# First projection of block one, layer 0: from three column chunks in turn to two halves of the contraction

**Profiler page.** The page is one execution under the profiler, slowest core; times in us unless marked ns, Lnnn a source line. Parts: engine busy times, 40 slices in busy tenths (PEclk is TensorE's granted clock), DMA queues, the critical chain, the costliest instruction groups (busy, mean ns, idle before and its releaser), DMA issues.

```text
span 1665.5 us, 25170 instructions
## 1 busy us (share of the span) xinstructions
PE 1632.2 (98%) x9480; PEld 1368.3 (82%) x9480; DVE 1248.8 (75%) x1640; ACT 982.0 (59%) x1348; POOL 88.0 (5%) x105
## 2 busy tenths in 40 slices
PE   8999999999999999999999999999999999999998
PEld 5867888877777888899988888899988787887876
DVE  3876988877778565568676666568588988899887
ACT  4675544466754445546655445546657777677774
POOL 2150000004200000000000000000000000000000
PEclk9999999999999999999999999999999999999999
DMA  9747788845548555644365555544348999999994
GB/s 344 248 183 270 253 293 289 268 157 172 209 161 293 180 199 177 200 152 152 102 202 179 200 180 198 177 152 149 118 152 285 344 346 333 338 323 343 345 336 163
DMA packets 263287, 381.58 MB, mean 229 GB/s; under 512 B 8299, under 2 KB 197025, under 8 KB 263186
## 3 DMA queue, kind: packets, MB, share of 16 engines
q1 hardware_dynamic: 261520, 377.26, 67.9%
q0 software_dynamic: 1104, 1.76, 0.4%
q10 hardware_dynamic: 562, 1.18, 0.2%
HBM read 379.12 MB, written 1.05 MB: 228 GB/s over the span
## 4 chain that ended last, share of the span: by engine, by line
PE 82%; DVE 9%; ACT 4%; DMA 1%; issue 1%; POOL 1%; ACTq 0%; DVEq 0%
PE bank L2257 56%; PE bank L2305 10%; PE bank L2307 5%; DVE w_low L1306 4%; PE bank L2353 3%; ACT w_high L678 3%; DVE mod_sums L1424 1%; DMA raw<-in_w_in_dram 1%; PE bank L2851 1%; PE bank L2401 1%; PE bank L2601 1%; DVE turned L1387 1%; PE bank L2629 1%; DMA x<-in_x_dram 1%; DVE h_high_and_low L1376 0%
## 5 line engine op out<-in xcount | busy, mean ns | idle before, releaser
L1306 DVE TENSOR_TENSOR w_low<-raw,w_high 128x2048 fp32r<-128x2048 f32 (+3 forms) x314 | 687.1, 2192 | 175.8 <-ACT w_high L678 174.1
L678 ACT ACTIVATE w_high<-raw 128x2048 fp32r<-128x2048 f32 (+2 forms) x334 | 596.5, 1792 | 181.7 <-PE bank L2257 178.8
L2257 PE MATMUL bank<-w_high,h_high_and_low 128*128 128x512 f32 (+2 forms) x1536 | 484.5, 386 | 7.0 <-DVE w_low L1306 6.2
L2257 PEld LDWEIGHTS bank<-w_high,h_high_and_low 128*128 128x128 f32 x1536 | 285.4, 188 | 69.6 <-DVE w_low L1306 12.2
L2257 PE MATMUL bank<-w_low,h_high_and_low 128*128 128x512 f32 (+2 forms) x768 | 291.5, 380 | 0.0
L2305 PE MATMUL bank<-h_high_and_low,w_high 128*128 128x512 f32 x864 | 221.0, 394 | 2.9 <-DVE turned L2002 1.4
L2257 PE MATMUL bank<-w_high,act_high 128*128 128x512 f32 x544 | 213.5, 392 | 2.8 <-DVE act_low L1760 2.1
L2257 PE MATMUL bank<-w_low,act_high 128*128 128x512 f32 x544 | 211.5, 389 | 0.0
L2257 PE MATMUL bank<-w_high,act_low 128*128 128x512 f32 x544 | 211.2, 388 | 0.0
L2305 PEld LDWEIGHTS bank<-h_high_and_low,w_high 128*128 128x128 f32 x864 | 155.7, 188 | 34.0 <-issue 5.1
L2257 PEld LDWEIGHTS bank<-w_low,h_high_and_low 128*128 128x128 f32 x768 | 144.7, 188 | 24.1
(11 more groups left out here) (350 smaller groups left out, 1772.2 us busy)
## 6 DMA issues: line engine op xcount, KB each, us to landing
raw<-in_w_gu_exp_dram SPq DMA_DIRECT2D x160, 512.0 KB, 5.6
raw<-in_w_in_dram SPq DMA_DIRECT2D x52, 1024.0 KB, 5.3
raw<-in_w_mod_dram SPq DMA_DIRECT2D x48, 1024.0 KB, 5.4
raw<-in_w_dn_exp_dram SPq DMA_DIRECT2D x40, 1024.0 KB, 6.5
raw<-in_w_mlp_in_dram SPq DMA_DIRECT2D x32, 1024.0 KB, 5.5
raw<-in_w_mlp_out_dram SPq DMA_DIRECT2D x32, 1024.0 KB, 5.0
raw<-in_w_gu_dense_dram SPq DMA_DIRECT2D x22, 1024.0 KB, 5.1
raw<-in_w_out_dram SPq DMA_DIRECT2D x16, 1024.0 KB, 5.2
```

The lines of the kernel that those rows point to most:

```text
L678: return nc.scalar.activation(dst, src, ACT.Copy, scale=scale)
L1306: V.tensor_tensor(wlo[w % SPLIT][:, 0:n], raw[raw_of(w) % RAW][:, 0:n], whi[w % SPLIT][:, 0:n].bitcast(F32), ALU.subtract).then_inc(raw_us ...
L2257: ins = T.matmul(out, lhsT, rhs, start=start and i == 0, stop=stop and i == len(pairs) - 1)
```

**Old kernel.**

| | us |
|---|---|
| median of three runs | 1666.01 (1665.6 to 1668.48) |
| the profiled execution, its time | 1667.36 |
| the profiled execution, its span | 1665.5 |
| TensorE busy in it | 1632.2 (98% of the span) |
| VectorE busy | 1248.8 (75%) |
| ScalarE busy | 982.0 (59%) |
| GpSimd busy | 88.0 (5%) |

**Task.**

```python
mod = silu(c) @ w_mod[l] + b_mod[l]              # w_mod: 1024 x 6144
sh1, sc1, gt1, sh2, sc2, gt2 = jnp.split(mod, 6, axis=-1)
h = rms_norm(x, g_norm_mix[l]) * (1.0 + sc1[:, None]) + sh1[:, None]
proj = h @ w_in[l]                               # w_in: 1024 x 1952
q_d, k_d, v_d, cq, ckv, k_rope = jnp.split(proj, cuts, axis=-1)   # 512, 512, 512, 256, 128, 32 columns
q_d = rms_norm(q_d.reshape(B, S, 8, 64), g_q_dil[l]); k_d = rms_norm(...)      # per head
o_dil = dilated_attention(q_d, k_d, v_d, positions, slopes)
# the latents cq, ckv (and the rotated key k_rope):
q = rms_norm(cq, g_cq) @ w_q_up                  # 256 x 768
kv = rms_norm(ckv, g_ckv) @ w_kv_up              # 128 x 1024
q_rot, k_rot = rope(rms_norm(q[..., 64:], g_qr), pos), rope(rms_norm(k_rope, g_kr), pos)
o_mla = softmax((q_nope @ k_nope + q_rot @ k_rot) * scale) @ v
x = x + gt1 * (concat([o_dil, o_mla]) @ w_out[l])
```

**Modification.** What it does, part by part:

1. **Order of the transfers.** The quarters of `w_mod` come behind w-1, w0, w1 and w2 instead of w-1, w-1, w0 and w1, and the six pieces of the projection come as halves: w0, w1, w2 are blocks 0 to 3 of the three chunks, w3, w4, w5 are blocks 4 to 7.
2. **TensorE** multiplies the first halves of all three chunks between the quarters of `w_mod` (`chunk(c, half, rows)`), then the second halves: of chunk 0, then w4, then w5 for the first 128 tokens, then the turned latents, then w5 for the last 128 tokens. The fillers of line 2368 between them are gone; one filler of line 2481 is added. The dilated queries' banks are now 2 and 3, the keys' 0 and 1, the latents are turned into banks 6 and 7. `turn_positions` comes in the middle of the first halves.
3. **ScalarE** splits w0 before it spreads the first inverse roots, copies the turned blocks 4 to 7 of `x` out of banks 2 and 3 (two copies of 128x512, `xt_out_a`), so that the banks are free, and splits w3, w4 and w5 before it stores chunk 0. Then come the split of w6, the store of chunk 1, the split of w7, `latents_high`, `dilated_squares(0)`, the store of chunk 2, the guess, and Sin with its two table loads, which stood between the split of w5 and the store of chunk 1 before.
4. **VectorE** does positions and angles within the first norm, and w7's low part before `dilated_sums`.
5. The half-wise split of w2 is gone; the counts of its two semaphores shift by one where the experts use them too, and so do those of `xt_out_a`. Layer 1 keeps its order.

```diff
-    after = {(0, 0): [-1, -1, 0, 1], (0, 1): [-1, -1, 0, 1], (0, 4): [W_IN_LAST + 1] * 4}
+    after = {(0, 0): [-1, 0, 1, 2], (0, 1): [-1, 0, 1, 2], (0, 4): [W_IN_LAST + 1] * 4}
...
+    QK_BANKS, LATENT_BANKS = ((2, 0), (6, 4)), ((6, 7), (0, 1))
...
+            split_to(0)
+            store_rs(0)
             store_rows(0, 0, 1)
-            store_rs(0)
             high_pair(0)
+            act.wait_ge(h_turned, 4)
+            for b in range(2, 4):
+                ins = copy(hf1[:, 512 * b:512 * b + 512], psum[b][:, :])
+            ins.then_inc(xt_out_a, 1)
             store_rows(0, 1, 1)
-            split_to(0)
+            split_to(1)
             high_pair(1)
             store_rows(0, 0, 2)
             store_rows(0, 1, 2)
-            split_to(1)
+            split_to(2)
+            store_rows(0, 0, 3)
             high_pair(2)
-            store_rows(0, 0, 3)
             store_rows(0, 1, 3)
-            split_half(2, 0)
+            split_to(3)
             high_pair(3)
...
-            split_to(w + 2)
-            split_to(w + 3)
-            act.wait_ge(used, w + 2)
+            split_to(w + (3 if l else 5))
+            act.wait_ge(used, w + 2 if l else 4)
             store_product(4, 1536, W_IN - 1536)
...
             if l == 0:
+                split_to(6)
+                act.wait_ge(used, 5)
+                store_product(QK_BANKS[0][0], 0, 512)
+                split_to(7)
+                latents_high()
+                act.wait_ge(proj_out, 2)
+                dilated_squares(0)
+                act.wait_ge(used, 6)
+                store_product(QK_BANKS[0][1], 512, 512)
+                rsqrt_guess(16)
                 act.wait_ge(setup_v, SETUP_TRIG)
                 nc.scalar.activation(trig[:, :, :, :], trig[:, :, :, :], ACT.Sin).then_inc(setup_a, 1)
                 load_ln_exp()
...
             act.wait_ge(proj_out, 4 * l + 3)
             dilated_squares(1)
...
+            scaled_pair(0)
+            rest_to(0)
+            low_pair_of(0)
+            scaled_pair(1)
+            low_pair_of(1)
+            rest_to(1)
+            store_vectors()
+            store_positions()
+            rest_to(2)
+            scaled_pair(2)
+            low_pair_of(2)
+            angles()
+            rest_to(3)
+            scaled_pair(3)
+            low_pair_of(3)
...
-        keep_busy(2, 5, 0)
...
+        chunk(0, 0, (0, 1))
+        chunk(0, 0, (2, 3))
+        pe.wait_ge(loaded, 16 * N_LOADS)
+        T.transpose(psum[0][:, 0:N_ROWS], stage, ident).then_inc(setup_t, 1)
+        multiply_first(4)
+        pe.wait_ge(xt_out_a, 1)
+        chunk(1, 0, (0,))
+        turn_positions()
+        multiply_first(5)
+        reduce_first(4)
+        chunk(1, 0, (1, 2))
+        reduce_first(5)
+        chunk(1, 0, (3,))
+        multiply_first(6)
+        pe.wait_ge(setup_v, SETUP_TRIG - 1)
+        chunk(2, 0, (0,))
+        multiply_first(7)
+        chunk(2, 0, (1,))
+        reduce_first(6)
+        chunk(2, 0, (2,))
+        reduce_first(7)
+        chunk(2, 0, (3,))
+        chunk(0, 1, range(4))
...
+                natural(4, 4, 512, [psum[q_bank + t] for t in range(TT)], False, True)
+                natural(5, 4, 512, [psum[k_bank + t] for t in range(TT)], False, True, tiles=[0])
+                turn_latents()
+                natural(5, 4, 512, [psum[k_bank + t] for t in range(TT)], False, True, tiles=[1])
             pe.wait_ge(lat_low, l + 1)
```

More of the change, by code:

```diff
@@ L477, in load_behind, with load_natural @@
                 load(MOD_PLACE[l, s, q], rows_of_k(a["w_mod"][l])[:, 4 * (q % 2):4 * (q % 2) + 4, c0:c0 + 512])
[L478 to L483, removed]
+        def load_natural(w, w0, chunks, halves_first=False):
+            parts = [(half, chunk) for half in range(2) for chunk in chunks] if halves_first \
+                else [(half, chunk) for chunk in chunks for half in range(2)]
+            for half, (c0, n) in parts:
+                load(raw_of(w0), rows_of_k(w)[:, 4 * half:4 * half + 4, c0:c0 + n])
+                load_behind(w0)
+                w0 += 1
         def take(w, b, k):
@@ L488, in _ @@
             w = l * L1
-            load_natural(a["w_in"][l], w, [(1536, W_IN - 1536), (0, 512), (512, 512)])
+            load_natural(a["w_in"][l], w, [(1536, W_IN - 1536), (0, 512), (512, 512)], l == 0)
             w += 6
@@ L844, in _, with dilated_squares, latents_high @@
             rsqrt_guess(6)
-            split_to(w + 5)
-            if l == 0:
+            def dilated_squares(i):
+                square_job([(square[:, 512 * t:512 * t + 512], nat[:, t, 512 * i:512 * i + 512], None) for t in range(TT)])
+            def latents_high():
+                act.wait_ge(lat_float, l + 1)
+                copy(lathi, latent).then_inc(lat_high, 1)
+            if l == 0:
+                split_to(6)
[8 more added lines that the diff above has]
+                rsqrt_guess(16)
                 act.wait_ge(setup_v, SETUP_TRIG)
@@ L849, in _ @@
                 load_ln_exp()
[L850 to L862, removed]
+            else:
+                split_to(w + 5)
+                act.wait_ge(used, w + 4)
+                store_product(QK_BANKS[1][0], 0, 512)
+                act.wait_ge(proj_out, 4 * l + 2)
+                dilated_squares(0)
+                latents_high()
+                split_to(w + 6)
+                rsqrt_guess(16)
+                split_to(w + 7)
+                act.wait_ge(used, w + 6)
+                store_product(QK_BANKS[1][1], 512, 512)
             act.wait_ge(proj_out, 4 * l + 3)
@@ L1307, in rest, with rest_half @@
                             ALU.subtract).then_inc(raw_used, 1)
-        def rest_half(w, half, count, it, per, n=D):
+        def rest_half(w, half, count, it, per):
             if isinstance(it, int):
@@ L1383, in scaled_block @@
                     .then_inc(h_float, 1)
+                return
+            if n == 0 and k >= 4:
+                dve.wait_ge(xt_out_a, 1)
+                V.scalar_tensor_tensor(f, f, scale(k), rs_row, ALU.mult, ALU.mult).then_inc(h_float, 1)
                 return
@@ L1535, in first_norm, with scaled_pair @@
             norm_rows()
-            for q in range(4):
+            def scaled_pair(q):
                 store_first(q)
@@ L2486, in _, with chunk @@
         reduce_first(3)
[L2487 to L2492 removed]
+        def chunk(c, half, rows):
+            bank, n = ((4, W_IN - 1536), (QK_BANKS[0][0], 512), (QK_BANKS[0][1], 512))[c]
+            wh, wl = piece(3 * half + c)
             for k in rows:
                 pe.wait_ge(h_low, 4 * half + k + 1)
[L2495 to L2496 removed]
+                for t in range(TT):
+                    cols = slice(k * n, (k + 1) * n)
                     hs, ls = hhi[:, 4 * half + k, P * t:P * t + P], hlo[:, 4 * half + k, P * t:P * t + P]
[L2498 removed]
+                    ins = passes(psum[bank + t][:, 0:n], [(hs, wh[:, cols]), (hs, wl[:, cols]), (ls, wh[:, cols])],
                                  half == k == 0, half == 1 and k == 3)
[L2500 to L2518 removed]
+            if rows[-1] == 3:
+                ins.then_inc(used, 1)
         def turn_positions():
```

123 lines of the change are left out of this document (40 added, 83 removed).

**Predicted.** It took transfers to bound the start to about 41 us, TensorE to 68, then a ScalarE and VectorE chain. TensorE's 3.4 us gain is lost to uncovered Sin, leaving 1.2 us later: 1666.0 + 1.2 = 1667.2, range 1663.8 to 1670.0.

**Outcome.** New time over old: 1.0017, so close to no change.

| | before | after |
|---|---|---|
| median, us | 1666.4 (1665.42 to 1672.62, 17 runs) | 1670.34 (1667.98 to 1671.94, 17 runs) |
| ratio | | 1.0017 (95% interval 1.0009 to 1.0025) |
| the profiled execution: time, span | 1667.36, 1665.5 | 1667.98, 1666.0 |
| TensorE busy | 1632.2 | 1631.5 |

The ratio makes it 2.8 us (1.5 to 4.2) slower, 1668.8 on the median of 1666.01 shown first; the plain quotient of the two medians is 1.0024, also in the interval. The profiled execution of the changed kernel is the shortest of its 17, so its span says little.

A forecast was written before the change was run, and what follows sets the result against it.

The forecast's parts named there:

- the 0.2% named as the bound: About what a measurement of this kernel can tell from no change: 0.2%, or 3.3 us.
- The start: TensorE to the end of chunk 0: first half ends at 29.1, the whole chunk at 52.3 us.
- The rival of a late weight piece: In the first half, w1 lands late, at 26.5 us, delaying everything after by 2.1 to 2.5: 1669.5; chance 0.16.
- the sum of products: TensorE's work added up: chunk 0 ends at 52.3, w4 and half of w5 at 60.7, turned latents at 61.3 us.
- The up-projection: TensorE starts it at 64.4 us against 67.82 before, 3.4 us ahead, and ends it at 71.3.
- The added wait: Uncovered loads and Sin on ScalarE, 2.8 us from 67.5; squares at 70.3, TensorE idle 71.3 to 75.8, 1.2 us later.
- the latents' chain: From turned latents at 61.3: VectorE's gains 1.26, ScalarE's high part 0.83, VectorE's low part 0.95, ready at 64.3 us.
- The clock: Rival: TensorE's clock falls to 1.2 GHz in the 4.4 us gap at 71.3, 1.5 us more: 1668.7; chance 0.11.
- the likeliest case: The forecast itself: 1667.2 us, with its own range 1665 to 1669; chance 0.60.
- The table drain: Rival: each ScalarE table switch adds a drain of 1.38 us, 2.8 more than the forecast: 1670.0; chance 0.04.
- TensorE's gain carries through: Rival: ScalarE's chain is not last, loads and Sin find cover, all 3.4 us arrive: 1662.6; chance 0.09.
- Not given back later: The 1.2 us shift stays behind the start, as TensorE is busy 98% of the span.

The follow-up runs named there:

- the second trace: The changed kernel profiled again with no edit; 1670.34 us, ratio 1.0017.
- the doubled Sin: Changed kernel with a second Sin of one number and its table loads right behind the first; 1673.17 us, ratio 1.0039.
- that chain shortened in two more places: Changed kernel with Sin early, VectorE's first dilated sums ahead of w7's low part, and latents turned in the middle of w5's first-half products; 1665.55 us, ratio 0.9991.
- Sin early: Changed kernel with Sin and its two table loads moved behind the split of w3, into a ScalarE wait of 2.83 us; 1667.67 us, ratio 1.0002.
- the filled kernel: Changed kernel with the last three up-projection products repeated six times in TensorE's gap before turn_dilated(0); 1668.27 us, ratio 1.0009.
- the sums first: Changed kernel with Sin early, and VectorE making the first dilated sums ahead of w7's low part; 1665.62 us, ratio 0.9990.
- the kernel before with Sin late: Kernel before the change, with Sin and its loads moved behind the first dilated guess; 1666.95 us, ratio 1.0008.

**Why the prediction was right, and where its sum was too small.**

It forecast no change that a measurement can tell, 1.2 us slower; measured are 2.8 slower by the ratio. 1668.8 lies in the range 1663.8 to 1670.0; the median of the changed kernel's own 17 runs, 1670.34, lies just above it. 0.17% is below the 0.2% named as the bound, but the interval excludes zero: it is a small loss.

*The start.* The first half of chunk 0 ends at 29.12 (24.42 + 4.70 in the chain), predicted 29.1. ScalarE stores chunk 0 from 52.77, predicted 52.3 for its last product. w4's low part is ready at 52.79, predicted 52.5. The turned latents start at 61.14, predicted 60.7. The rival of a late weight piece did not happen; the sum of products was 0.4 us short (0.1 in the second trace, where the latents start at 60.78). That 29.1 came out so well is partly luck: the prediction built it on the landing and the split of w1, but TensorE gets there without a wait, in 24 products from 24.42, and w1's split, begun at 23.64, was in time.

*The up-projection* was predicted at 64.4 and started at 65.19, behind a stall of 0.49 that the sum had not: the way from the turned latents to `lat_low` takes 4.0 us instead of 3.6 (the six products 0.86 with what follows them, where 0.6 was taken, and 0.1 more at the hand-overs).

*The added wait*, the core of the prediction, came as described: loads and Sin bare behind the guess, predicted at 67.5, measured at 68.25, and 2.86 us instead of 2.8. The squares were predicted 1.2 us later than before and came 1.97 later: of the 0.8 more, 0.44 are TensorE's sum and 0.4 the latents' chain. In the second trace they come 1.61 later. **The mis-sized term is this one**: 70.3 is a long sum, 1.1% short of 71.11, and what it is short of falls whole into the small difference from 69.14. It makes 0.8 us of the 1.3 by which the shift at the experts (2.54) exceeds 1.2; the rest is the clock's.

*The clock* was kept out of the sum, as a rival of 0.11 with 1.5 us more. It fell in both traces, so it was no alternative but a part of the likeliest case. The step that failed is the one that set this chance: the trace of before had no idle stretch of that length and could not tell how likely the fall was. The page of the Trainium skill named there (TensorE: Matmul & The Clock Gate, HAM oscillation) warned of it, and these traces agree: 4.17 and 4.14 us idle, then 0.58 and 0.50. Its price, put at 1.5 us, was 0.56 and 1.43, and came by another way. The prediction let VectorE's chain wait for TensorE, with 2 to 3 us of room; the room sufficed, and the price came from GpSimd, whose biases the prediction took to move with the chain and nothing more.

*The table drain* of the Trainium skill (ScalarE: Activation LUTs, What ACT_TABLE_LOAD costs) did not come (see the doubled Sin above). *TensorE's gain carries through* fell as argued, but its condition was wrong too: cover for Sin alone was to bring all 3.4 us. With Sin covered, only 0.76 us of TensorE's 2.6 reaches the experts (a third of it by the shorter collision), since the chain of ScalarE and VectorE is last; with that chain shortened in two more places it is 1.86.

*Not given back later*: right, the shift of 92.98 is that of 1231.62. What then blurs the measured times lies behind that mark, in two places. One is the stretch ahead of the experts. From the product with `small_logits` to the third group of products with `picks` it takes 8.70 us in the trace of before (where the clock fell), 7.66 and 8.70 in the two of the changed kernel, 8.75 with Sin early, and 7.28 in the filled kernel, with the sums first, and in the kernel before with Sin late. The other three have 8.57 to 8.62. The busy times of one stretch of 2 us (columns as above), with Sin early:

```profile
1240.00:1242.00 2.00, 1.16 (x5) 0.76 (x4) 1.82 (x9) 1.15 (x2) 0.00 (x0) 0.80 0.00 0
```

and with Sin early and the sums first:

```profile
1240.00:1242.00 2.00, 1.16 (x9) 0.94 (x8) 1.81 (x7) 1.20 (x1) 0.00 (x0) 1.00 0.00 0
```

All kernels have the same instructions there, and the two lines differ in the granted clock, 0.80 and 1.00. So up to 1.5 us of difference between single executions can be this. The other place is the very end: from the first issue of an output transfer to the end of the span it takes 5.32 to 7.19 us in the ten traces, 6.65 before, 5.32 and 6.64 in the two of the changed kernel. The two places together are 2.36 of the 2.9 us between the spans of these two, and they are why the first profile, 2.5 us late at the experts, is only 0.5 us longer than the kernel before. How much of the difference between two medians of a dozen they make was not measured. Whether the state of the clock there depends on what an edit does 1150 us earlier, or on nothing, stays open.

**What to carry to other kernels.**

When a faster engine leaves the critical path, look at what stands uncovered on the chain that takes over: an operation that was free in a wait must move with the wait, not keep its place in the program. Where a change opens an idle stretch on TensorE (of 4 us and more here; 2 us did nothing), count on work at half the clock behind it, unless something fills it, and look for who is released late by it. Read small effects at marks in the traces rather than by medians, since a stretch with a changeable clock far behind (1.5 us here) and the output transfers at the end (1.9 us) can hide or feign as much as the change itself.

**What the runs showed of the hardware.**

- After an idle stretch of 4.1 to 6.9 us the granted clock was between 0.50 and 0.83 in one to three stretches of 4 us (three traces of two kernels, every one with such a stretch); after 1.7 to 2.05 us it stayed at 1.00 (four traces). It also falls where TensorE has short products and waits of at most 0.85 us each (7.28 us at the full clock, up to 8.75 with a fall), and there not in every execution.
- VectorE's operations of 0.2 us on 48 columns lasted until GpSimd's addition or copy beside them ended (1.29, 1.19, 0.50 us). Those that began 1.2 us or more behind the start of a multiplication by a constant of GpSimd's (`TENSOR_SCALAR`, 1.5 us) kept their 0.2 us (89.74 in the first trace, 90.33 and 90.57 in the second); one on 16 columns that began 0.22 us behind such a start took 0.43. GpSimd's own operations kept their durations.
- A load of ScalarE's tables costs 1.28 us whichever way it switches, and the next instruction starts 0.01 to 0.02 us behind it.
- From the first issue of an output transfer to the end of the span the same four transfers took 5.32 to 7.19 us in ten traces.
